# Samples' key pages loaded as features by keys, and the samples' attention done by rows, in a hybrid decoder step

**Profile.** How to read it: one execution, slowest core, us unless ns; L and a number is a source line. 1 busy time by engine, 2 the same in 40 slices (tenths; PEclk the granted TensorE clock), 3 DMA queues, 4 the chain that set the end, 5 groups by cost and what they waited for, 6 DMA issues and landing times. The chain is left out here.

```text
span 1991.3 us, 26462 instructions
## 1 busy us (share of the span) xinstructions
PE 1608.4 (81%) x9248; PEld 1230.6 (62%) x9249; DVE 1123.5 (56%) x2250; ACT 682.1 (34%) x1305; POOL 296.6 (15%) x257
## 2 busy tenths in 40 slices
PE   4998889697988948888385999996996199999940
PEld 2875479586877833555354999992443067777720
DVE  2443832589898845776414333233554277777748
ACT  2112511445555413445004011101121066666634
POOL 0211810211222210000100000001331410000022
PEclk7997966798998978999576999997997599999975
DMA  9113022456655558300603010105211558993244
GB/s 374 42 31 123 0 82 76 146 174 230 217 202 173 172 196 286 91 1 1 211 22 143 30 58 29 58 32 210 74 53 43 184 201 293 358 358 126 95 150 169
DMA packets 65650, 274.59 MB, mean 138 GB/s; under 512 B 10956, under 2 KB 32902, under 8 KB 53910
## 3 DMA queue, kind: packets, MB, share of 16 engines
q1 hardware_dynamic: 48654, 168.47, 23.7%
q0 software_dynamic: 12160, 88.11, 12.7%
q10 hardware_dynamic: 4752, 16.91, 2.1%
HBM read 237.08 MB, written 80.30 MB: 159 GB/s over the span
## 5 line engine op out<-in xcount | busy, mean ns | idle before, releaser
L1118 DVE TENSOR_SCALAR_CACHE_REDUCE hits<-scores,search_ints 128x384 bf16<-128x384 f32 (+2 forms) x192 | 171.2, 941 | 1.3 <-DVE pb L109 0.2
L2639 DVE TENSOR_TENSOR w_moe_rest<-w_moe,w_moe_high 128x1024 fp32r<-128x1024 f32 x128 | 151.8, 1221 | 19.1 <-ACT w_moe_high L2567 15.6
L2073 PE MATMUL ps<-w_o,mix 128*128 128x512 f32 x288 | 131.7, 618 | 20.7 <-DMA w_o<-w_o 20.7
L122 PE MATMUL ps<-h_high,w_mix_high 128*128 128x344 f32 x384 | 126.4, 329 | 21.3 <-DVE h_t_rest L1968 21.3
L2567 ACT CAST w_moe_high<-w_moe 128x1024 fp32r x128 | 131.7, 1046 | 13.6 <-PE ps L124 8.7
L123 PE MATMUL ps<-w_b_rest,hb_high 128*128 128x512 f32 (+1 forms) x384 | 131.5, 342 | 0.0
L123 PE MATMUL ps<-h_t_rest,w_mix_high 128*128 128x344 f32 x384 | 124.7, 325 | 0.0
L124 PE MATMUL ps<-h_high,w_mix_rest 128*128 128x344 f32 x384 | 124.5, 324 | 0.0
L1982 DVE TENSOR_TENSOR prod<-sig,ps 128x688 f32<-128x688 f32 x24 | 20.9, 871 | 169.2 <-ACT sig L1951 169.2
L2532 PE MATMUL ps<-w_moe,moe_hid_t 128*128 x256 | 115.1, 592 | 1.3 <-ACT moe_y L2586 1.3
L2073 PEld LDWEIGHTS ps<-w_o,mix 128*128 128x128 f32 x288 | 56.5, 198 | 90.6 <-issue 69.6
(11 more groups left out here) (463 smaller groups left out, 3840.6 us busy)
## 6 DMA issues: line engine op xcount, KB each, us to landing
w_moe<-w_moe SPq DMA_DIRECT2D x16, 2048.0 KB, 9.7
win_s<-win POOLq DMA_DIRECT2D x16, 1279.4 KB, 6.7
w_ada_late<-w_ada_late SPq DMA_DIRECT2D x16, 1024.0 KB, 6.8
w_moe<-w_moe SPq DMA_DIRECT2D x16, 1024.0 KB, 9.2
slot_rows<-moe_y ACTq DMA_DIRECT2D x32, 512.0 KB, 7.7
w_mix<-w_mix SPq DMA_DIRECT2D x10, 1408.0 KB, 6.0
xb<-x_tiles SPq DMA_DIRECT2D x24, 512.0 KB, 5.7
win_s<-win POOLq DMA_DIRECT2D x8, 1535.2 KB, 7.2
```

Source lines behind the costliest of these rows:

```text
L122: nc.tensor.matmul(out, w_high, x_high, start=start, stop=False)
L1118: ch.do(dve.tensor_scalar(hits[j % 2][:, 0:w], k.scores[:, k.score_off[j]:k.score_off[j] + w], level[:, j:j + 1].bitcast(F32), 0.0, ALU.is ...
L2073: last = nc.tensor.matmul(bank(k, 2 * u + c), mix[u][:, kk, :], w_o[:, kk, c * 512:(c + 1) * 512], start=kk == 0, stop=kk == KD - 1)
L2639: dve.tensor_tensor(w_lo[:, c, :], w[:, bass.ds(at + c * UW, UW)], w_hi[:, c, :].bitcast(F32), ALU.subtract)\
```

**Starting point.**

| | us |
|---|---|
| median of 3 runs | 2003.05 (1996.89 to 2014.76) |
| profiled execution | 1993.15 |
| its span on the core | 1991.3 |
| PE busy / DVE busy | 1608.4 / 1123.5 |
| granted PE clock, mean | 0.875 |

**Computes.**

```python
dots = einsum('bqhd,bld->bqhl', iq, ik_all) * IDX_DIM ** -0.5        # 8 index heads of 32
score = einsum('bqhl,bqh->bql', relu(dots), iw * IDX_HEADS ** -0.5)  # over 2048 past keys and the own one
_, idx = top_k(score, 256)
...
k_sel, v_sel = cache_k[phys, off], cache_v[phys, off]                # pages by page_table; own key joined
o = softmax(q . k_sel * HEAD_DIM ** -0.5) @ v_sel                    # 8 heads, 2 key heads, 64 wide
...
# dilated attention: 3 groups x 4 heads over 128 window keys and the own key; one softmax over all groups
```

**Change tried.** What it does, stage by stage:

- The host lays out the key pool and the index key pool transposed, a page as features by keys. The 16 pages of a sample are read in eight *halves*, a half being two pages of each of the 8 samples, 16 transfers of 64 KB. SP loads halves 0 to 2 in the first projection (8 transfers in each of the first six tiles) and halves 3 to 5 in the index stage, each transfer after a load of the page number into a register (`fetch_pages`); POOL gathers the index keys (32 gathers) and halves 6 and 7 (32 gathers).
- In the index stage the sample loop is gone. Queries are placed so that sample b gives rows in PSUM partitions 32(b % 4) and up; four matmuls that differ in their column tile fill a bank. These steps are put between the prompt's items at the points listed in `after`. The prompt's dots use quarters of 32 partitions without padding; relu runs in pieces of up to 512 columns for two heads in turn. `w_b[0]` is loaded here after half 2 is used, and split by ACT and DVE at t = 7. `w_b[2]` is loaded in the dilated stage. The samples' scores go through DRAM (`score_d`).
- In the prompt's attention one slice of `w_ada_late` a step is used (two at step 14), rows of the reciprocals are spread before the last transposes and inverted before the next question of the search; window keys (3 MB), two of three window values (2 MB) and the score rows are loaded there, the three early value gathers are not. Eight small transfers bring the level.
- The samples' attention has 16 partitions for each sample (8 heads, twice) and keys on the free axis: the mask, the maximum, the exponential and the sum are row operations; probabilities are transposed (16 blocks) and multiplied with values in four column tiles.

```diff
+EARLY_HALVES = 3
+
+
+def fetch_pages(k, sp, keys, first, at, count, loaded):
+
+    flat = keys[:].rearrange("p b c -> p (b c)")
+    for i in range(count):
+        page = sp.value_load(k.pages[0:1, first + i:first + i + 1], min_val=0, max_val=POOL_PAGES - 1)
+        sp.dma_start(flat[:, (at + i) * P:(at + i + 1) * P],
+                     k.ins["pool_kt"].rearrange("(a p) c -> a p c", p=P)[bass.ds(page, 1)].rearrange("a p c -> (a p) c"))\
+            .then_inc(loaded, 16)
+
...
-            sp.dma_start(k.w_b[0][:], ins["w_b"][0]).then_inc(wb_loaded, 16)
+            sp.dma_start(k.pages[:], ins["page_list"]).then_inc(pages_loaded, 16)
+            sp.wait_ge(pages_loaded, 16)
             for n in range(NT):
                 u = n % 2
                 if n + 2 < NT:
                     sp.wait_ge(h_raw, n + 1)
                     sp.dma_start(xt[u][:].rearrange("p k t -> p (k t)"), ins["x_tiles"][n + 2]).then_inc(x_loaded[u], 16)
+                if n < 2 * EARLY_HALVES:
+                    fetch_pages(k, sp, k.kt_early[n // 2], 16 * (n // 2) + 8 * (n % 2), 8 * (n % 2), 8, kt_loaded)
                 sp.wait_ge(rotated, n + 1)
...
+            for dst, name in ((ik_page, "index_key_page"), (ik_part, "index_key_part"), (emask, "head_mask"), (wmask, "sum_mask"),
+                              (kt_page, "key_page"), (kt_part, "key_part")):
+                sp.dma_start(dst[:], ins[name]).then_inc(small_loaded, 16)
             clear_old(k, sp)
+            fetch_pages(k, sp, kt[3], 16 * 3, 0, 16, kt_loaded[3])
+            fetch_pages(k, sp, kt[4], 16 * 4, 0, 16, kt_loaded[4])
+            sp.wait_ge(keys_done, EARLY_HALVES)
+            sp.dma_start(k.w_b[0][:], ins["w_b"][0]).then_inc(w_loaded, 16)
+            fetch_pages(k, sp, kt[5], 16 * 5, 0, 16, kt_loaded[5])
+            for h in (3, 4, 5):
+                sp.wait_ge(kt_loaded[h], 16 * 16)
+            sp.wait_ge(w_loaded, 16)
+            sp.wait_ge(own_score_ready, 1)
+            sp.dma_start(k.score_d[:, PAST:], own_score[:], allow_slow_non_contiguous=True).then_inc(scores_stored, 16)
+            sp.wait_ge(sum_taken, 1)
+            sp.dma_start(k.score_d[:, 0:PAST].rearrange("b (j c) -> b j c", j=4), rows32[:]).then_inc(scores_stored, 16)
+            sp.wait_ge(scores_stored, 32)
 
         @block.gpsimd
         def _(pool):
...
+    after = {end[4]: ["queries"], end[5]: ["own", 0, 1], end[5] + 2: [2], end[5] + 4: [3], end[5] + 6: ["index0"], end[6]: [4],
+             end[6] + 2: ["index1"], end[6] + 4: ["sums"], end[6] + 6: [5], end[7]: [6, 7]}
...
+                for j in range(4):
+                    pool.indirect_dma_start(ikt[:, b, j * P:(j + 1) * P], None, ins["pool_ikt"],
+                                            bass.IndirectOffsetOnAxis(ap=ik_rows[:, b, j:j + 1], axis=0)).then_inc(ik_loaded, 16)
+            for h in (6, 7):
+                for i in range(16):
+                    pool.indirect_dma_start(kt[h][:].rearrange("p b c -> p (b c)")[:, i * P:(i + 1) * P], None, ins["pool_kt"],
+                                            bass.IndirectOffsetOnAxis(ap=kt_rows[:, h - 6, i:i + 1], axis=0)).then_inc(kt_loaded[h], 16)
+            pool.wait_ge(ik_loaded, 16 * 4 * NS)
+            for h in (6, 7):
+                pool.wait_ge(kt_loaded[h], 16 * 16)
...
+            def dots(n):
+                t, g, a, i = items[n]
+                c, w = chunks[t][i]
+                if n >= 3:
+                    pe.wait_ge(relu_done, 2 * (n - 2))
+                for r in range(2):
+                    quarter = slice(32 * (2 * a + r), 32 * (2 * a + r) + 32)
+                    last = nc.tensor.matmul(D2[n % 3][:, r * 512:r * 512 + w], k.iq_t[quarter, g, t * P:(t + 1) * P],
+                                            k.ik_t[quarter, c:c + w], start=True, stop=True)
                 last.then_inc(dots_done, 1)
 
...
+            def keys(h):
+                if h >= EARLY_HALVES:
+                    pe.wait_ge(kt_loaded[h], 16 * 16)
+                if h == 7:
+                    pe.wait_ge(sum_taken, 1)
+                elif h:
+                    pe.wait_ge(keys_taken, h)
+                for i in range(2):
                     for q in range(4):
-                        last = nc.tensor.matmul(IDOT[:, q * 32:(q + 1) * 32], ik_t[:, q * P:(q + 1) * P],
-                                                iq_d[:, bass.ds(b, 1)].rearrange("p b r h -> p (b r h)"), start=True, stop=True)
-                    last.then_inc(dots_s, 1)
-                    pe.wait_ge(kt_a, b + 2)
...
+                for r in range(2):
+                    x = heads.index((t, g, a, r))
+                    if i == 0 and x >= 2:
+                        act.wait_ge(relu_used, x - 1)
+                    nc.scalar.activation(relu[r][:, c:c + w], D2[n % 3][:, r * 512:r * 512 + w], ACT.Relu).then_inc(relu_done, 1)
+                for what in after.get(n, ()):
+                    if what in ("index0", "index1"):
+                        u = int(what[-1])
+                        act.wait_ge(ikd_done, u + 1)
+                        nc.scalar.activation(ikt[:, 4 * u, :], B7, ACT.Relu).then_inc(ikd_relu, 1)
+                    elif what in range(8):
+                        act.wait_ge(keys_done, what + 1)
+                        nc.scalar.copy(k.sa[:, what * 256:(what + 1) * 256], key_bank[what][:, 0:256]).then_inc(keys_taken, 1)
+                if t == NT - 1:
+                    high(next(pieces))
 
...
+                if t == 3 and h == 0:
+                    prepare()
+                if t == 5 and h == 0:
+                    place()
+                if t == 6 and h == 0:
+                    weigh()
+                if t == NT - 1:
+                    rest(next(rests))
+                    if h == 5:
+                        dve.wait_ge(sum_done, 1)
+                        dve.tensor_copy(rows32[:], B7[0:32, :]).then_inc(sum_taken, 1)
...
             load(0)
             load(1)
+            sp.dma_start(k.w_b[2][:], ins["w_b"][2]).then_inc(w2_loaded, 16)
...
-        return [m] if m < KD else [KD + 2 * (m - KD), KD + 2 * (m - KD) + 1] if m < KD + 4 else []
+        return [m] if m < 2 * KD - 2 else [m, m + 1] if m == 2 * KD - 2 else []
...
+            for g in range(BG):
+                sp.dma_start(k.kw[g][:].rearrange("p b j c -> p b (j c)"),
+                             ins[f"win_k_t{g}"].rearrange("b p j c -> p b (j c)")).then_inc(windows_loaded, 16)
...
+            sp.wait_ge(bias_ready, NT - 2)
+            for g in range(2):
+                sp.dma_start(k.vw[g][:], ins[f"win_v{g}"].rearrange("b p c -> p b c")).then_inc(windows_loaded, 16)
+            for b in range(NS):
+                at = 32 * (b % 4) + 16 * (b // 4)
+                sp.dma_start(k.score[at:at + 16, :], k.score_d[b].partition_broadcast(16)).then_inc(rows_loaded, 16)
+            sp.wait_ge(windows_loaded, 16 * (BG + 2))
+            sp.wait_ge(rows_loaded, 16 * NS)
             sp.wait_ge(level_final, 1)
-            sp.dma_start(k.levels[0:NS, NT - 2:], level_s[0:P - NPG + 1:NPG, :]).then_inc(level_moved, 16)
-            sp.wait_ge(level_moved, 16)
+            for b in range(NS):
+                at = 32 * (b % 4) + 16 * (b // 4)
+                sp.dma_start(k.levels[at:at + 16, NT - 2:NT - 1], level_s[16 * b:16 * b + 16, :]).then_inc(level_moved, 16)
...
-            for b in range(3):
-                pool.wait_ge(pages_cleared, 1)
-                pool.indirect_dma_start(k.v_early[b][:, 0:RUN, :].rearrange("p r c -> p (r c)"), None, ins["pool_v"],
-                                        bass.IndirectOffsetOnAxis(ap=k.runs[:, b:b + 1], axis=0)).then_inc(k.v_loaded[b], 16)
...
-                transposes(m, range(early_groups(m), len(groups(m))))
                 if g == 0 and t >= 1:
                     spread_rden(t - 1)
+                transposes(m, range(early_groups(m), len(groups(m))))
...
-                ask(m)
                 if g == 0 and t >= 1:
                     invert(t - 1)
+                ask(m)
...
+            level = k.levels[:, NT - 2:NT - 1].bitcast(F32)
+            ch.do(dve.tensor_scalar(above[:], score[:], level, 0.0, ALU.is_gt, ALU.add, accum_out=n_above[:]))
+            dve.wait_ge(cleared, 1)
+            dve.wait_ge(tr_done, 1)
+            src = B[0][:, 0:BG * 2 * NS].rearrange("p (g j b) -> p g j b", g=BG, j=2)
+            for i in range(2):
+                for j in range(2):
+                    for a in range(2):
+                        rows, c = slice(64 * a, 64 * a + 64), 16 * i + 2 * j + a
+                        dve.tensor_copy(q_z[rows, :, j, 4 * i:4 * i + 4, c], src[rows, :, j, 4 * i:4 * i + 4]).then_inc(q_placed, 1)
+            dve.tensor_copy(kb_own[:], B[1][:, 0:BG * 2 * NS].rearrange("p (m b) -> p m b", b=NS)).then_inc(k_taken, 1)
+            ch.link(dve.tensor_scalar(equal[:], score[:], level, None, ALU.is_equal))
             ch.do(dve.tensor_scalar(room[:], n_above[:], -1.0, float(TOPK), ALU.mult, ALU.add))
```

(42 more changed lines are left out.)

722 lines of the change are left out of this document (315 added, 407 removed).

**Estimate beforehand.** The prediction took 212 us of the span to serve eight tokens, PE being waited for in the index stage's sample loop and the samples' attention. 1993.15 - 73 - 11 - 67 = 1842, plus 3 gives 1845, range 1808 to 1900.

**Effect.** The kernel now needs 8.4% less time.

The changed kernel takes 1837.44 us (median of 4 runs, 1835.43 to 1840.58), the kernel before 2007.79 beside it: a ratio of 0.9157, with an interval of 0.9109 to 0.9206. The forecast was 1845. The profiled executions are 1837.1 and 1993.15 us, 156 apart, where the sum said 151. In a later series the same kernel gave 1842.13 against 2002.47, a ratio of 0.9212 (0.9185 to 0.9240), so the gain is 160 to 170 us.

What follows compares the result with a forecast made beforehand.

Steps and rivals of the forecast that it cites:

- what was added for scatter: Whole kernel: 3 us added to 1842, since the profiled execution lay 9.9 below the median of the three shown.
- Chain two: Index stage: POOL's 64 gathers at 1.35 us take 86, then halves 6 and 7; ends at 280 to 285.
- Chain one: Index stage: ACT and DVE over the prompt's heads take 94.5 us, ending near 282.
- Chain three: Index stage: SP's register-addressed fetches at 1.5 us each, hidden behind the other work.
- rival 4: SP's 96 fetches bound both stages; gains eaten up from 3.5 us each, 2040 us at 4 each; chance 0.03.
- Rival 2: Index stage: each gather waits out a DVE step of 1.36 us, POOL needs 167, time 1921; chance 0.07.
- of the wait of 12.9 us I count 7 as gained: Prompt's attention: moving the three early gathers from in front of the first weight slices saves 7 us.
- of 13.8 us I count 8: Prompt's attention: spreading the reciprocals before the late pieces saves 8 us of PE's wait, bounds 0 and 13.
- The stall that I priced at 4 us: Prompt's attention: the merge at step 18 waits for the parts behind the later modulation, 4 us, between 0 and 8.
- The gathers and the last window are hidden: Samples' attention: the gathers (8 MB) and last window arrive before the values are wanted, 30 us into the stage.
- Rival 3: Prompt's reordering brings nothing, the merge stalls, PE in samples' attention stays at half clock: 1868 us; chance 0.12.
- Rival 1: Index stage: SP's fetches cost 2 to 2.5 us or gathers 1.6; time 1862 to 1870; chance 0.16.

Runs made afterwards that it cites:

- e1: Changed kernel with half 6 of the key pages fetched by SP instead of gathered by POOL: index stage 95.6 us instead of 107.2.
- e2: Changed kernel with the first index-key product moved from the seventh piece of tile 6 to the end of tile 6: index stage 107.2 us, unmoved.
- e6: Kernel before, with the three early value gathers moved to the head of the samples' attention: prompt's attention 206.9 us instead of 222.5, ratio to before 0.9984.
- e5: Changed kernel with the reciprocals' spread in its old place on PE, ACT and DVE: prompt's attention 215.0 us instead of 214.3.
- e4: Changed kernel with the late modulation taken in its old steps (one slice a step for 8, then two for 4): prompt's attention 210.1 us instead of 214.3.
- e7: Changed kernel with the samples' value products issued one column tile after another instead of taking turns: samples' attention 55.5 us instead of 36.5.
- e11: Changed kernel with seven of DVE's eight score steps per tile in the index stage left out: index stage 96.9 us instead of 107.2, one execution.
- e9: Changed kernel with score rows, key windows and two value windows loaded at the head of the samples' attention, not in the prompt's: samples' attention 73.1 us instead of 36.5.
- e3: Changed kernel with half 6 fetched by SP and the first index-key product at the end of tile 6: index stage 95.0 us instead of 107.2.

**Why the prediction was right.**

**The sum.** The forecast gains were 73, 11 and 67 us, together 151; measured were 72.3, 8 and 75.9 (176, 222.5 and 112.5 less the new lengths), together 156. The forecast of 1845 is 8 us above the profiled 1837.1: 5 from this sum and 3 from what was added for scatter. The two large terms carry it. The errors inside the stages are larger than that and partly cancel, as the next paragraphs show; that part of the agreement is luck.

**Index stage: right in the sum, and for the reason given for one chain.** 103.7 us against a forecast of 103. Chain two, POOL, was the last, and its forecast was close, partly since misses cancelled: distances of 1.44 instead of 1.35 made the last gather start at 275.4 instead of 273, though the first had started 2 us early (184.9); it landed 2.5 us after its start instead of 4; and PE's product, the copy and the weight piece behind it took 4.4 us instead of 2.5. e1 shows that this chain is the bound, e2 that DVE's is not, and SP's last fetch was out at 245.5. Chain one was sized 8 us too long: it took 86.4 us instead of 94.5 and, begun at 184.5, ended at 270.9 instead of 282, even with the hole of 6 us in tile 6. The terms that were too high are tiles 2 and 3 (14.9 us with the first small steps among them, where 17 and a share of 9 had been counted) and the pairs (2.7, 3.1 and 3.45 us at tiles 4 to 6, where 3.0, 3.4 and 3.7 stood). Chain three was oversized most: 1.09 us from fetch to fetch instead of 1.5. The row that I took had another issue's arithmetic and waits in it; rival 4 needed 3.5. (Its price was also wrong by its own terms: 4 us a fetch, 2.3 above its bound of 1.7, for 96 fetches is 221 us, thus 2066 and not 2040.)

**Rival 2 was wrong in its size, not in its kind.** A gather does wait out the step of DVE that is running when it begins: the row at 267.36 above ends 0.81 us after the end of the DVE step that began at 267.22 and took 1.29, the one at 874.36 ends 0.74 after the scan. But it begins in the middle of a step, and over half of them meet none that holds them (34 of 63 distances are the undisturbed 1.25); the toll is 0.19 us on the mean, not 1.36. The Trainium skill ("SBUF — State Buffer", section Who interferes with whom) says that a VectorE instruction with two inputs in SBUF is in the way of GpSimd instructions that read there, and infers that the writing of descriptors is not held by it. The rows differ from that inference, if it is meant for gathers too: the scan and the score steps have two such inputs, and the gathers wait for their end. Which part of a gather is held the rows don't tell, since a gather also reads its row numbers (`key_rows`, `ik_rows`) in SBUF, and that the page's rule would hold. The two times that the prediction takes from this page, 620 and 3100 ns, stand in an earlier section of it, on bandwidth pools.

**Prompt's attention: right in the sum, wrong in each term.** Forecast −11, measured −8. The term "of the wait of 12.9 us I count 7 as gained" was too small: without the gathers in front the kernel before loses 15.6 us of this stage (e6), of which the wait for slices is 9.1; where the other 6 lie is not shown. By its own numbers, 3 MB at 300 to 350 GB/s, it should have been 9 to 10. The term "of 13.8 us I count 8" for the spread order is nought (e5): part of the wait moved to the exponentials. That PE, ACT and DVE hand one another the same work, so that none can gain alone, is my reading; no run separates it. The stall that I priced at 4 us exists, but not where I put it: the merge waited 1.5 us for its parts, and some 4 us come from the later modulation (e4), 2.6 of them from the bank that it keeps from the scores of step 16. The terms now are −15.6, 0, +4 and +1.5, thus −10, where −8 was measured. The 2 us between are no more than the stage's scatter; the new transfers and the eight level transfers instead of one (7.6 us from their first issue to the stage's end, 6.4 before, 6.7 to 8.0 in the other runs) may have a part in them.

**Samples' attention: right mechanism, sizes too high.** 36.6 us against 45 to 46. The values took 7.2 and not 12, as PE had the full clock (PEclk 1.00 from 895 to 902.5) and four column tiles share their time (e7: 18 us). DVE's chain took 19.8 us and not 23: I had added 3 for window scores that PE had ready at 878.2, before the scan was over. That was not safe: in e4 and e11, with a granted clock of 0.67 and 0.68 in this stage instead of 0.79, DVE did wait 3.3 and 2.8 us for them, and the stage took 39.7 and 41.0 us. Weights, transpose and copies behind the values took 2.5 and not 4. "The gathers and the last window are hidden" held; what I passed over is that the prefetch in the stage before is worth 36 us (e9), half of this stage's gain, since the products with the windows' keys need its bytes.

**Rival 3** had one of its three parts come true (the reordering brought nothing) and half of another (the merge stalled for 1.5 us, the scores of step 16 for 2.6), and they were outweighed by the gathers. Rival 1's second half (gathers at 1.6) was the near one, with 1.44 measured: with POOL as the bound, 64 gathers make 0.6 us of the stage out of each hundredth of a microsecond.

**What to carry over.**

When several queues feed one stage, work out when each ends, and move work from the last to the one with room; then work it out again, since e3 had only turned the queues round. A wait that was shortened on an engine that others feed in a ring came back at another hand-over (e5): count as gained only what no partner waits for. A prefetch into a stage with idle DMA engines (share 0.33 before, 0.42 with it) cost nothing that could be seen there, and saved 36 us in the stage that needs its bytes first (e9), more than the 20 us that 6 MB take at the 316 GB/s moved there, since they shared the DMA engines with the gathers and both DVE and PE stood still for them.

**What the hardware showed.**

- A gather of 128 rows of 512 bytes costs POOL 0.94 us at a distance of 1.25, the same as one of 8 KB rows (the value rows in e9: 0.94, 1.24 to 1.25 apart). One that begins during a two-input step of VectorE ends 0.81 to 0.83 us after that step's end, 0.74 after the scan's, however long the step is: it took 4.84 us beside the scan. A step that has only just begun doesn't hold it: in the traces of the changed kernel and its edits 20 gathers of the index stage began 0.01 to 0.08 us after a score step and took 0.94 or 0.95 (in the changed kernel those at 228.83, 234.53 and 235.79), while all 222 that began 0.11 us or more after one, with more than 0.13 us of it left, were held. It holds for a plain subtraction of two tensors too (e11, the timelines of POOL and DVE):

```profile
257.48 1.58 POOL L675 DMA_INDIRECT keys_t<-pool_kt,key_rows  x1 [0.30 <-issue]
...
257.28 0.96 DVE L842 TENSOR_TENSOR w_b_rest<-w_b,w_b_high_first 128x768 fp32r<-128x768 f32 x1 [3.61 <-DVEq L856]
```

It is not a matter of two tensors alone: the first head's multiply, a TENSOR_SCALAR with one tensor and a column of weights, does the same (changed kernel; it ends at 249.54, the gather at 250.36):

```profile
249.14 1.22 POOL L675 DMA_INDIRECT keys_t<-pool_kt,key_rows  x1 [0.30 <-issue]
...
248.79 0.75 DVE L853 TENSOR_SCALAR scores<-relu,iw 128x1024 f32<-128x1024 f32 x1 [2.95 <-ACT relu L779]
```

- A load of a register, its address and the issue of a 64 KB transfer together take SP 1.09 us, sixteen in a row.
- PE was busy and at 0.96 of its clock from 224 to 232, idle from 232 to 237, and at 0.50 (1.2 GHz) from 237 to 268 while busy for 30.7 of 31 us. The four products of a pair of heads in tile 6 (1792 columns) took 1.77 us ahead of the wait and 3.36 behind it; four of 512 columns took 3.79, where in e2 at full clock, from 255 on, they take 1.99. In e2 the wait is 0.9 us and the products behind it still take 3.78, until 252. What brought the clock down was not found.

```profile
224.00:232.00 8.00, 8.00 (x68) 3.08 (x60) 3.41 (x8) 4.71 (x11) 6.17 (x7) 0.96 0.57 180
232.00:237.00 5.00, 0.05 (x2) 0.00 (x0) 3.66 (x4) 1.96 (x4) 3.82 (x4) 0.79 0.99 419
237.00:268.00 31.00, 30.69 (x108) 8.63 (x108) 16.08 (x17) 17.24 (x31) 24.56 (x22) 0.50 0.33 90
```
